# A decoder block on one Trainium2 core: the first token tile of the expert lookup is turned before its norm is known, and the norm is put in afterwards

## The chip, the cores and the metric

The kernel runs on one core of one Trainium2 chip. Its engines work side by side, each with its own instruction list, and meet at semaphores: TensorE (PE: matrix products and 128x128 transposes into the eight PSUM banks `pb`), VectorE (DVE), ScalarE (ACT), GpSimd (POOL, which here issues the gathers of expert rows), SyncE (SP, which issues the weight loads), and 16 DMA engines that carry out all transfers. The metric is the time of one execution on the device in microseconds (us), the median of several runs. Everything is in float32. A float32 product stands in the trace as two MATMUL records, a transpose as one.

## The reference, cut to what matters

The block has two halves on 256 tokens of 1024 channels. The first is token mixing: an input projection, sparse attention with three branches beside a convolution branch, a gated merge and an output projection. The second is the part that the change is in, a product-key expert layer. Per token tile of 128 tokens it is

```
x1   = x + rmsnorm(mix_out) * gate1              # end of the first half
h2   = rmsnorm(x1) * vec1 + vec2                 # vec1, vec2: scale and shift per channel
q    = h2 @ w_q                                  # 16 query halves of 128 columns
s    = q . sub_keys                              # 128 scores per half
s1,s2 = top 16 of each of the two halves of a head; their 256 sums, top 16 of them
w    = softmax of the 16 sums
y    = sum over 8 heads x 16 experts of w * gelu(h2 . u[e]) * v[e]
out  = x1 + rmsnorm(y) * gate2
```

`rmsnorm(x1)` is x1 divided by the root of its mean square, one number per token. It stands in front of a linear map. So `q = (x1*vec1 @ w_q + root * (vec2 @ w_q)) / root`, with the root per token.

Each token needs 128 experts, each a row of 8 KB (u and v together): 256 gathers of 128 rows, 1 MB each, 268 MB in all. Nothing can be gathered before the first index is known, which needs the norm, the queries and the scores of the first head of the first tile.

## The kernel before, in words

The order of every engine is written out by hand. The part around the change begins when attention is done.

- TensorE multiplies the attention output of tile 0 by its weights, then the merged tile 0 by the output weights (`out_part(0, k)`, line 798). While ACT and DVE work out the two norms of tile 0 (`first_norms` in both), it fills the time with the attention output product of tile 1: `attention_out_half(1, j)`, line 732, one j at a time, eight products of 128 columns each. Three of the eight stand before the transposes of tile 0, five behind the first scores.
- `h2_transposes(0)` (line 806) turns the normed rows `h2` into PSUM banks 2 and 3. DVE (line 1407) and ACT (line 1078) take four 128x128 blocks each out of PSUM, with scale and shift per channel, into `h2T`. `query_columns(0)` and `(1)` (line 847) and `subkey_scores(0)` and `(1)` (line 830) follow. ACT copies queries (line 1120) and scores (line 1109) out of PSUM.
- DVE's `first_unit` (from line 1541) finds the best expert of every token (its index at line 1549), then the next seven (line 1533). POOL starts the first gather on the former and the second on the latter.
- `merged(q)` (lines 1372 and 1374) is DVE's gated merge of two columns of tiles of the attention output. It frees the PSUM bank that `attention_out_half` wants two pairs later, so `attention_out_half(1, 4)` waits for `merged(4)` and `attention_out_half(1, 6)` for `merged(5)`.
- The gathers (line 525) go into 12, later 16 places in SBUF. Gather 10 waits for the last `out_part(1, k)`. From gather 12 on, each waits until TensorE has used the row that stood in its place (`expert_chunk`, line 818, four rows at a time, with the scale matrices of line 1104).
- TensorE's remaining queries and scores, and the output projection of tile 1, stand between these; `token_norms(1)` on DVE and its squares on ACT make the norm of tile 1, which the third chunk's place in ACT's list stands behind.

Of the kernel before, what the change touches and what calls it, by code (L numbers as in the profile page):

```python
# [190 lines left out]
def build(nc, a, out):  # L191
    ctx = ExitStack()
    with ctx:
# [59 lines left out]
        junk = sc[:, 0:1024]  # L253
        tmp = pair[:, D:2 * D]
# [277 lines left out]
        def _(pe):  # L532
# [191 lines left out]
            def attention_out_half(t, j):  # L724
# [4 lines left out]
                if side == 0 and MERGE_BANK_BEFORE[q] >= 0:  # L729
                    pe.wait_ge(v_m, MERGE_BANK_BEFORE[q] + 1)  # L730
                for k in range(DT):
                    last = mm(pb[:, MERGE_BANK[q], side * P:(side + 1) * P], tile_at[SLOT[tile]][:, k * P:(k + 1) * P],  # L732
                              hT[:, k, t * P:(t + 1) * P], start=(k == 0), stop=(k == DT - 1))
                last.then_inc(ring_used if t else p_ao, 1)
# [67 lines left out]
            def h2_transposes(t):  # L802
                for j in range(DT):
                    if j % 4 == 0:
                        pe.wait_ge(v_h2, 4 if t else 1 + j // 4)
                    last = nc.tensor.transpose(pb[:, OUT_BANK[t] + j // 4, (j % 4) * P:(j % 4 + 1) * P],
                                               h2[:, t, j * P:(j + 1) * P], ident[:, :])
# [26 lines left out]
            def query_columns(i):  # L834
# [6 lines left out]
                pe.wait_ge(ring_in[SLOT[T_WQ + m]], 16 * TURN[T_WQ + m])  # L841
                for k in range(DT):
                    if ts[0] and k % 4 == 0:
                        pe.wait_ge(a_h2T, DT // 2 + k // 4 + 1)
                    elif ts[0] == 0:
                        pe.wait_ge(a_h2T if k >= 4 else v_h2T, k % 4 + 1)
                    last = mm(pb[:, i % 2, 0:P], tile_at[SLOT[T_WQ + m]][:, k * P:(k + 1) * P],  # L847
                              h2T[:, k, ts[0] * P:(ts[0] + 1) * P], start=(k == 0), stop=(k == DT - 1))
# [8 lines left out]
            for j in range(3):  # L857
                attention_out_half(1, j)
            h2_transposes(0)
            pe.wait_ge(sub_in, 16)  # L860
            query_columns(0)
            query_columns(1)
            subkey_scores(0)
            subkey_scores(1)
            for j in range(3, DT):
                attention_out_half(1, j)
# [14 lines left out]
            h2_transposes(1)  # L881
            pe.wait_ge(a_h2T, DT // 2 + 2)
# [13 lines left out]
        def _(act):  # L896
# [153 lines left out]
            def first_norms():  # L1050
# [9 lines left out]
                root(2, TT + 2, 4)  # L1060

# [13 lines left out]
            def first_h2_out():  # L1075
                act.wait_ge(p_h2T, 2)
                for j in range(DT // 2, DT):
# [624 lines left out]
```

## Time and profile before

| what | us |
|---|---|
| median of 3 runs | 1042.84 (1042.38 to 1042.88) |
| the profiled execution | 1042.01 |
| its span in the profile | 1040.3 |
| TensorE busy | 919.8 (88%) |
| VectorE busy | 731.4 (70%) |
| ScalarE busy | 294.0 (28%) |
| GpSimd busy | 330.9 (32%) |
| mean granted TensorE clock | 0.97 |
| the gather queue (292.59 MB) | 69.0% of 16 engines' span |

Times in the profile count from the start of its span. The profiled execution took 1.7 us more than its span and 0.83 us less than the median of the runs. "Busy" of TensorE hides short waits, since the end of each product is modelled; the start times of the first instruction of each kind are better for that.

### The profile page before, as it was taken

To read this page: it belongs to the slowest core of one execution; us is meant where nothing else is said; L and a number is where in the kernel's file an instruction comes from. 1 tells how busy PE (TensorE), PEld (TensorE's weight loads), DVE (VectorE), ACT (ScalarE), POOL (GpSimd) and SP (SyncE) were. 2 spreads that over 40 slices of the span, in tenths; PEclk is the share of its full clock that TensorE was granted. 3 is DMA by queue.
4 is the path that set the end of the run, shared out by engine and by line. 5 is a ranking of instruction groups with operands and counts; after the bars stand their busy time and mean duration, and the time that the engine had idled before them with its cause. 6 is when DMAs were issued, how large, how long until landed. Compare 5 with 4: busy or idle time off the path is not lost.

```text
span 1040.3 us, 11468 instructions
## 1 busy us (share of the span) xinstructions
PE 919.8 (88%) x3509; PEld 555.8 (53%) x3509; DVE 731.4 (70%) x1933; ACT 294.0 (28%) x813; POOL 330.9 (32%) x327
## 2 busy tenths in 40 slices
PE   8999999999999999999999877878597687887876
PEld 6788888887646675556565333323233232333332
DVE  6699799664574277966867766866777777677454
ACT  4211122265474123322322221221412212212222
POOL 0100002011000044344534745445354444445420
PEclk9999999999999999999999989998999988999999
DMA  9977947888105669999999999999999999999994
GB/s 364 403 262 202 368 158 293 328 326 146 65 19 194 272 255 422 403 399 422 421 421 421 421 423 423 422 423 424 421 423 424 421 424 423 422 424 422 422 423 166
DMA packets 63148, 361.94 MB, mean 348 GB/s; under 512 B 7484, under 2 KB 8140, under 8 KB 30062
## 3 DMA queue, kind: packets, MB, share of 16 engines
q0 software_dynamic: 43136, 292.59, 69.0%
q1 hardware_dynamic: 19950, 68.61, 17.9%
q8 instruction: 29, 0.48, 0.2%
q14 instruction: 33, 0.27, 0.1%
HBM read 359.58 MB, written 1.59 MB: 347 GB/s over the span
## 4 chain that ended last, share of the span: by engine, by line
PE 55%; DMA 33%; DVE 5%; ACT 3%; SPq 2%; issue 1%; POOL 1%; POOLq 0%; ACTq 0%; DVEq 0%
DMA arena<-in_peer_uv,idx 21%; PE pb L562 20%; PE pb L818 18%; DMA ring<-in_peer_uv,idx 11%; PE pb L732 3%; PE pb L798 3%; PE pb L679 2%; PE pb L847 2%; DVE arena L1512 2%; DMA arena<-in_w_ada 2%; PE pb L742 2%; PE pb L597 1%; PE pb L702 1%; POOL arena L525 1%; ACT sig L1104 1%
## 5 line engine op out<-in xcount | busy, mean ns | idle before, releaser
L818 PE MATMUL pb<-arena,sig 128*128 128x512 f32 x416 | 195.2, 621 | 28.6 <-ACT sig L1104 28.6
L562 PE MATMUL pb<-hT,ring 128*128 128x256 f32 x752 | 162.8, 379 | 0.5 <-ACT arena L923 0.5
L818 PE MATMUL pb<-ring,sig 128*128 128x512 f32 x288 | 137.5, 621 | 25.6 <-ACT sig L1104 25.6
L525 POOL DMA_INDIRECT arena<-in_peer_uv,idx x104 | 121.0, 1163 | 116.7 <-PE pb L818 91.1
L1512 DVE CUSTOM_DVE_ANT_0 arena<-arena,sig 128x1024 f32<-128x1024 f32 x104 | 124.4, 1224 | 44.7 <-DMA arena<-in_peer_uv,idx 44.2
L562 PEld LDWEIGHTS pb<-hT,ring 128*128 128x128 f32 x752 | 142.8, 190 | 21.0 <-ACT arena L923 1.7
L818 PEld LDWEIGHTS pb<-arena,sig 128*128 128x128 f32 x416 | 81.4, 199 | 135.8 <-issue 135.6
L1101 ACT ACTIVATE gl<-dot 128x4 f32<-128x4 f32 (+1 forms) x73 | 14.9, 205 | 386.1 <-DVE dot L1512 353.4
L1512 DVE CUSTOM_DVE_ANT_0 ring<-ring,sig 128x1024 f32<-128x1024 f32 x72 | 87.5, 1224 | 34.4 <-DMA ring<-in_peer_uv,idx 33.9
L818 PEld LDWEIGHTS pb<-ring,sig 128*128 128x128 f32 x288 | 56.7, 202 | 102.3 <-issue 102.1
L525 POOL DMA_INDIRECT ring<-in_peer_uv,idx x72 | 82.5, 1146 | 87.6 <-PE pb L818 77.8
L818 PE MATMUL pb<-qk,sig 128*128 128x512 f32 x160 | 82.5, 654 | 28.4 <-ACT sig L1104 28.4
L1232 DVE SCALAR_TENSOR_TENSOR y<-arena,cols,y x240 | 95.2, 481 | 0.0
L1104 ACT ACTIVATE sig<-ident,cf 128x128 f32<-128x128 f32 x256 | 82.8, 390 | 16.7 <-DVE cf L1516 16.7
L525 POOL DMA_INDIRECT qk<-in_peer_uv,idx x40 | 48.2, 1205 | 121.4 <-PE pb L818 71.1
L1512 DVE CUSTOM_DVE_ANT_0 qk<-qk,sig 128x1024 f32<-128x1024 f32 x40 | 49.5, 1236 | 29.7 <-DMA qk<-in_peer_uv,idx 29.2
L476 POOL DMA_DIRECT2D arena<-in_w_ada x32 | 17.1, 540 | 165.1 <-DVE modst L1180 129.2
L818 PEld LDWEIGHTS pb<-qk,sig 128*128 128x128 f32 x160 | 31.4, 203 | 70.2 <-issue 70.1
L1180 DVE CUSTOM_DVE_ANT_0 arena<-arena,sc 128x1024 f32<-128x1024 f32 x32 | 37.8, 1221 | 8.5 <-DMA arena<-in_w_ada 7.9
L818 PE MATMUL pb<-pair,sig 128*128 128x512 f32 x44 | 21.8, 619 | 18.2 <-ACT sig L1104 18.2
L818 PE MATMUL pb<-hT,sig 128*128 128x512 f32 x72 | 35.5, 617 | 0.4 <-ACT sig L1104 0.4
L1323 DVE CUSTOM_DVE_ANT_0 pair<-pb,arena 128x128 f32<-128x128 f32 (+1 forms) x64 | 20.2, 353 | 21.1 <-PE pb L679 19.9
(319 smaller groups left out, 1220.2 us busy)
## 6 DMA issues: line engine op xcount, KB each, us to landing
ring<-in_w_stream SPq DMA_DIRECT2D x79, 512.0 KB, 7.0
arena<-in_w_ada POOLq DMA_DIRECT2D x32, 512.0 KB, 11.0
arena<-in_w_ada SPq DMA_DIRECT2D x12, 512.0 KB, 11.8
arena<-in_w_stream SPq DMA_DIRECT2D x8, 512.0 KB, 7.4
arena<-in_w1k SPq DMA_DIRECT2D x6, 512.0 KB, 8.2
more<-in_w_stream SPq DMA_DIRECT2D x5, 512.0 KB, 12.5
sig<-in_w_ada SPq DMA_DIRECT2D x4, 512.0 KB, 15.0
more<-in_w1v POOLq DMA_DIRECT2D x1, 2048.0 KB, 18.7
```

Of the source, the lines that this page charges most:

```text
L525: nc.gpsimd.indirect_dma_start(out=rowat[PLACE[n]], out_offset=None, in_=a["peer_uv"], in_offset=bass.IndirectOffsetOnAxis(ap=idx[:, c, e: ...
L562: last = mm(pb[:, bank, 0:SEQ], w[:, k * P:(k + 1) * P], src[:, k, :], start=(k == 0), stop=(k == DT - 1))
L679: mm(pb[:, n % 2, 0:2 * keys], qT[0:DQK, h, tt * P:(tt + 1) * P], kT[0:DQK, g, 1:3, 0:keys], start=True, stop=True).then_inc(p_s, 1)
L732: last = mm(pb[:, MERGE_BANK[q], side * P:(side + 1) * P], tile_at[SLOT[tile]][:, k * P:(k + 1) * P], hT[:, k, t * P:(t + 1) * P], start=( ...
L742: last = mm(pb[:, 4, 0:SEQ], ring[:, SLOT[T_CO + j], k * P:(k + 1) * P], y[:, k, :], start=(k == 0), stop=(k == DT - 1))
L798: last = mm(pb[:, OUT_BANK[t] + hf, :], y[:, k, t * P:(t + 1) * P], tile_at[SLOT[tile]][:, hf * 512:(hf + 1) * 512], start=(k == 0), stop= ...
L818: last = mm(pb[:, 4 + 2 * t + hf, :], diag[:, c % DEEP, e, :], rowat[PLACE[n]][:, D + hf * 512:D + (hf + 1) * 512], start=(i == 0 and e == ...
L847: last = mm(pb[:, i % 2, 0:P], tile_at[SLOT[T_WQ + m]][:, k * P:(k + 1) * P], h2T[:, k, ts[0] * P:(ts[0] + 1) * P], start=(k == 0), stop=( ...
L1104: fn(diag[:, b, s, :], ident[:, :], ACT.Copy, scale=cf[:, b, s:s + 1]).then_inc(a_dg, 1)
L1180: V_.tensor_tensor_reduce(out=w[:, s, :], in0=w[:, s, :], in1=cact, scale=1.0, scalar=0.0, op0=ALU.mult, op1=ALU.add, accum_out=modst[:, s ...
L1232: ins = V_.scalar_tensor_tensor(out=y[:, j, :], in0=upad[:, j, k:k + SEQ], scalar=w, in1=y[:, j, :], op0=ALU.mult, op1=ALU.add)
L1512: V_.tensor_tensor_reduce(out=u, in0=u, in1=h2[:, c // CPT, :], scale=1.0, scalar=0.0, op0=ALU.mult, op1=ALU.add, accum_out=dot[:, c % DEE ...
```

## The change

For token tile 0 alone:

- the transposes take the rows of `x` (the x1 above) without the norm, as soon as each half of them is written; DVE multiplies by `vec1` while it takes them out of PSUM, four blocks in one instruction, ACT takes no part in it;
- a 129th column of `h2T` holds 1024 times the shift `vec2` (ACT writes it at the end of attention), so the first two query products are 129 columns wide;
- ACT writes a diagonal matrix with the roots (`stdd`, 128x128), and one product with the matrix `ones` (all 1/1024) spreads them over the partitions in bank 7;
- DVE adds root times the extra column to each of the two queries, and ACT multiplies the scores by the reciprocal root as it copies them;
- the normed rows are turned a second time, behind the first scores, for all later query products; ACT takes all eight blocks out of PSUM;
- one and a half `attention_out_half(1, j)` stand before the first transposes instead of three; the other half of it follows the scores, and the other six the second transposes;
- `merged(4)` moves from before `first_unit` to behind its first seven further indices.

```diff
@@ TensorE
-            for j in range(3):
-                attention_out_half(1, j)
-            h2_transposes(0)
+            attention_out_half(1, 0)
+            attention_out_half(1, 1, range(0, 4))
+            turned_into(OUT_BANK[0], x[:, 0, :], v_x2, lambda b: b + 1)
             pe.wait_ge(sub_in, 16)
+            pe.wait_ge(a_h2T, 1)
             query_columns(0)
+            pe.wait_ge(a_z, DT + 1)
+            mm(pb[:, 7, 0:P], ones[:, :], stdd, start=True, stop=True).then_inc(p_rev, 1)
             query_columns(1)
             subkey_scores(0)
             subkey_scores(1)
-            for j in range(3, DT):
+            attention_out_half(1, 1, range(4, DT))
+            pe.wait_ge(a_s, 2)
+            turned_into(OUT_BANK[0], h2[:, 0, :], v_h2, lambda b: b + 1)
+            for j in range(2, DT):
                 attention_out_half(1, j)
@@ query_columns
+                wide = P + 1 if i < 2 else P
+                    if i < 2 and k % 4 == 0:
+                        pe.wait_ge(v_h2T, k // 4 + 1)
@@ ScalarE
+            fn(h2T[:, :, P:P + 1], vec4[:, 2, :].unsqueeze(2), ACT.Copy, scale=float(D)).then_inc(a_h2T, 1)
...
                 root(2, TT + 2, 4)
+                act.wait_ge(a_std, 3)
+                fn(stdd, ident[:, :], ACT.Copy, scale=std[:, 4:5]).then_inc(a_z, 1)
...
+                if i < 2:
+                    fn(ssb[:, 0, m, :], pb[:, 2 + i, 0:NK], ACT.Copy, scale=rstd[:, 4:5]).then_inc(a_s, 1)
+                    return
...
+                    if i < 2:
+                        fn(query[:, i, 0:P + 1], pb[:, i, 0:P + 1], ACT.Copy).then_inc(a_hv, 1)
+                        return
...
             first_norms()
-            first_h2_out()
             query_out(0)
             query_out(1)
             score_out(0)
             score_out(1)
+            first_h2_out()
@@ VectorE
-                root_bias(2)
+                for b in range(2):
+                    dve.wait_ge(p_h2T, b + 1)
+                    V_.tensor_tensor(h2T[:, 4 * b:4 * b + 4, 0:P], pb[:, OUT_BANK[0] + b, :].rearrange("p (j t) -> p j t", j=4),
+                                     vec4[:, 1, 4 * b:4 * b + 4].unsqueeze(2).broadcast_to((P, 4, P)), ALU.mult
+                                     ).then_inc(v_h2T, 1)
+                    if b == 0:
+                        root_bias(2)
...
-                dve.wait_ge(p_h2T, 1)
-                for j in range(DT // 2):
-                    V_.tensor_scalar(h2T[:, j, 0:P], pb[:, OUT_BANK[0], j * P:(j + 1) * P],
-                                     vec4[:, 1, j:j + 1], vec4[:, 2, j:j + 1], ALU.mult, ALU.add).then_inc(v_h2T, 1)
+                dve.wait_ge(p_rev, 2)
+                for i in range(2):
+                    dve.wait_ge(a_hv, i + 2)
+                    V_.scalar_tensor_tensor(out=query[:, i, 0:P], in0=pb[:, 7, 0:P], scalar=query[:, i, P:P + 1],
+                                            in1=query[:, i, 0:P], op0=ALU.mult, op1=ALU.add).then_inc(a_q, 1)
...
             first_norms()
-            merged(DT // 2)
...
                 dve.wait_ge(v_first, 2)
+                merged(DT // 2)
                 merged(DT // 2 + 1)
```

TensorE's list from the output projection of tile 0 (line 798) to that of tile 1, before. L732 is the attention output, L806 the transposes, L847 the queries, L830 the scores; a count is of products, each two records in the trace but for the transposes.

```order
L798 MATMUL pb<-arena,y 128x512 x16
L732 MATMUL pb<-hT,ring 128x128 x24
L806 MATMUL pb<-ident,sig 128x128 x8
L847 MATMUL pb<-qk,spare 128x128 x16
L830 MATMUL pb<-qk 128x128 x2
L732 MATMUL pb<-hT,ring 128x128 x40
L798 MATMUL pb<-arena,y 128x512 x8
```

The same stretch of TensorE's list in the changed kernel (line numbers are its own: L800 for 798, L733 for 732, L808 for 806, L852 for 847, L832 for 830; L869 is the product that spreads the roots).

```order
L800 MATMUL pb<-arena,y 128x512 x16
L733 MATMUL pb<-hT,ring 128x128 x12
L808 MATMUL pb<-ident,x 128x128 x8
L852 MATMUL pb<-qk,spare 128x129 x8
L869 MATMUL pb<-sc,ones 128x128
L852 MATMUL pb<-qk,spare 128x129 x8
L832 MATMUL pb<-qk 128x128 x2
L733 MATMUL pb<-hT,ring 128x128 x4
L808 MATMUL pb<-ident,sig 128x128 x8
L733 MATMUL pb<-hT,ring 128x128 x48
L800 MATMUL pb<-arena,y 128x512 x8
```

Twelve of the 24 products ahead of the transposes now stand behind the scores; eight transposes and one product are new.

VectorE's list from the second half of x to the first search, before (L1397 writes x, L1382 the bias of the root, L1407 takes blocks out of PSUM, L1372 and L1374 are `merged`, L1541 the first search):

```order
L1397 SCALAR_TENSOR_TENSOR x<-sc,rstd,x 128x512 x2
L1382 TENSOR_SCALAR bias<-parts 128x1
L1402 RECIPROCAL rstd<-std 128x1
L1404 TENSOR_SCALAR sig<-x,rstd 128x512 x2
L1407 TENSOR_SCALAR qk<-pb,vec 128x128 x4
L1372 TENSOR_TENSOR stdc<-pb,sig 128x256
L1374 TENSOR_TENSOR y<-stdc,arena 128x2x128
L1541 MAX v<-sc 128x8 x2
```

And in the changed kernel (L1418 for 1397, L1403 for 1382, L1431 for 1404, L1569 for 1541; L1422 is the multiplication by the scale, L1435 adds the shift to a query):

```order
L1418 SCALAR_TENSOR_TENSOR x<-sc,rstd,x 128x512 x2
L1422 TENSOR_TENSOR qk<-pb,vec 128x4x128
L1403 TENSOR_SCALAR bias<-parts 128x1
L1422 TENSOR_TENSOR qk<-pb,vec 128x4x128
L1429 RECIPROCAL rstd<-std 128x1
L1431 TENSOR_SCALAR sig<-x,rstd 128x512 x2
L1435 SCALAR_TENSOR_TENSOR qk<-pb,qk 128x128 x2
L1569 MAX v<-sc 128x8 x2
```

The bias of the root now stands behind one of the two multiplications, and `merged(4)` has gone from here to a place 15 instructions further on, directly ahead of `merged(5)`.

## Rows read from the trace of the kernel before

**Rows 1.** The page's chain that ended last, shares of the span by engine.

```profile
PE 55%; DMA 33%; DVE 5%; ACT 3%; SPq 2%; issue 1%; POOL 1%; POOLq 0%; ACTq 0%; DVEq 0%
```

**Rows 2.** Chain in order of time (start, length, what), 362 to 605 us.

```profile
362.89 0.42 DVE qk L1407
363.31 0.14 issue
...
367.84 0.49 PE pb L830 x2
...
404.42 0.28 ACT qk L1120
...
566.23 6.88 PE pb L818 x16
...
573.37 12.90 DMA arena<-in_peer_uv,idx
```

**Rows 3.** PE timeline (start, length, engine, line, operands, records, idle before).

```profile
356.89 5.52 PE L732 MATMUL pb<-hT,ring 128*128 128x128 f32 x48
362.25 1.04 PE L806 MATMUL pb<-ident,sig 128*128 128x128 f32 x8
363.44 4.03 PE L847 MATMUL pb<-qk,spare 128*128 128x128 f32 x32 [0.16 <-DVE qk L1407]
367.31 1.02 PE L830 MATMUL pb<-qk 128*128 128x128 f32 x4
368.17 9.40 PE L732 MATMUL pb<-hT,ring 128*128 128x128 f32 x80
377.40 7.03 PE L798 MATMUL pb<-arena,y 128*128 128x512 f32 x16
384.27 1.95 PE L847 MATMUL pb<-qk,V 128*128 128x128 f32 x16
386.06 1.95 PE L847 MATMUL pb<-qk,pair 128*128 128x128 f32 x16
```

**Rows 4.** ACT timeline.

```profile
361.00 0.29 ACT L1047 ACTIVATE std<-parts,bias 128x1 f32<-128x1 f32 x1
...
367.51 0.28 ACT L1120 ACTIVATE qk<-pb 128x128 f32<-128x128 f32 x1 [1.51 <-PE pb L847]
```

**Rows 5.** DVE timeline.

```profile
357.81 0.69 DVE L1391 TENSOR_TENSOR sc<-pb,sc 128x512 f32<-128x512 f32 x1 [6.02 <-ACT sc L1053]
...
358.73 1.41 DVE L1397 SCALAR_TENSOR_TENSOR x<-sc,rstd,x 128x512 f32<-128x512 f32 x2
...
362.89 1.36 DVE L1407 TENSOR_SCALAR qk<-pb,vec 128x128 f32<-128x128 f32 x4 [0.41 <-PE pb L806]
...
368.77 0.49 DVE L1541 MAX8 v<-sc 128x8 f32<-128x128 f32 x2 [3.73 <-ACT sc L1109]
...
373.25 0.42 DVE L1374 TENSOR_TENSOR y<-stdc,arena 128x256 f32<-128x256 f32 x1
```

**Rows 6.** POOL timeline: gathers 0 and 24.

```profile
371.33 1.00 POOL L525 DMA_INDIRECT qk<-in_peer_uv,idx  x1 [46.68 <-DVE idx L1549]
...
435.81 1.47 POOL L525 DMA_INDIRECT qk<-in_peer_uv,idx  x1 [5.97 <-PE pb L818]
```

**Rows 7.** Windows: stretch, length, busy of PE, PEld, DVE, ACT, POOL, clock, DMA share, GB/s.

```profile
400.00:420.00 20.00, 16.91 (x83) 10.87 (x81) 13.69 (x24) 9.73 (x24) 8.38 (x8) 1.00 1.02 423
...
600.00:620.00 20.00, 14.87 (x32) 6.31 (x31) 13.61 (x39) 2.66 (x10) 10.53 (x9) 0.93 1.02 424
```

**Rows 8.** Windows of 1 us: two dips and the end of the gathers.

```profile
437.00:438.00 1.00, 1.00 (x4) 0.43 (x3) 1.00 (x3) 0.00 (x0) 0.70 (x2) 1.00 0.64 246
...
452.00:453.00 1.00, 1.00 (x12) 1.00 (x11) 0.61 (x4) 0.32 (x1) 0.91 (x1) 1.00 0.87 270
...
1023.00:1024.00 1.00, 1.00 (x4) 0.25 (x2) 0.82 (x2) 0.09 (x1) 0.00 (x0) 1.00 0.33 139
...
1028.00:1029.00 1.00, 1.00 (x3) 0.19 (x1) 0.74 (x2) 0.20 (x1) 0.00 (x0) 1.00 0.06 25
```

More of the change, by code:

```diff
@@ L253, in build @@
         junk = sc[:, 0:1024]
+        stdd = sc[:, 512:512 + P]
         tmp = pair[:, D:2 * D]
@@ L722, in values, with attention_out_half @@
                         last.then_inc(p_o, 1)
-            def attention_out_half(t, j):
+            def attention_out_half(t, j, ks=range(DT)):
                 tile = T_AO + j
@@ L728, in attention_out_half @@
                 q, side = divmod(t * DT + j, 2)
-                if side == 0 and MERGE_BANK_BEFORE[q] >= 0:
+                if side == 0 and MERGE_BANK_BEFORE[q] >= 0 and 0 in ks:
                     pe.wait_ge(v_m, MERGE_BANK_BEFORE[q] + 1)
-                for k in range(DT):
+                for k in ks:
                     last = mm(pb[:, MERGE_BANK[q], side * P:(side + 1) * P], tile_at[SLOT[tile]][:, k * P:(k + 1) * P],
                               hT[:, k, t * P:(t + 1) * P], start=(k == 0), stop=(k == DT - 1))
-                last.then_inc(ring_used if t else p_ao, 1)
+                if DT - 1 in ks:
+                    last.then_inc(ring_used if t else p_ao, 1)
             def conv_pieces(n):
@@ L800, in out_part, with turned_into @@
                 return last
-            def h2_transposes(t):
+            def turned_into(bank, src, ready, count):
                 for j in range(DT):
                     if j % 4 == 0:
-                        pe.wait_ge(v_h2, 4 if t else 1 + j // 4)
-                    last = nc.tensor.transpose(pb[:, OUT_BANK[t] + j // 4, (j % 4) * P:(j % 4 + 1) * P],
-                                               h2[:, t, j * P:(j + 1) * P], ident[:, :])
+                        pe.wait_ge(ready, count(j // 4))
+                    last = nc.tensor.transpose(pb[:, bank + j // 4, (j % 4) * P:(j % 4 + 1) * P],
+                                               src[:, j * P:(j + 1) * P], ident[:, :])
                     if j % 4 == 3:
@@ L841, in query_columns @@
                 pe.wait_ge(ring_in[SLOT[T_WQ + m]], 16 * TURN[T_WQ + m])
+                wide = P + 1 if i < 2 else P
                 for k in range(DT):
[L843 to L848, printed above, removed]
+                    if i < 2 and k % 4 == 0:
+                        pe.wait_ge(v_h2T, k // 4 + 1)
+                    elif ts[0] and k % 4 == 0:
+                        pe.wait_ge(a_h2T, 1 + DT + k // 4 + 1)
+                    elif i >= 2 and ts[0] == 0:
+                        pe.wait_ge(a_h2T, 1 + k + 1)
+                    last = mm(pb[:, i % 2, 0:wide], tile_at[SLOT[T_WQ + m]][:, k * P:(k + 1) * P],
+                              h2T[:, k, ts[0] * P:ts[0] * P + wide], start=(k == 0), stop=(k == DT - 1))
                 last.then_inc(ring_used if ts[0] else p_q, 1)
@@ L880, in _ @@
             subkey_scores(5)
-            h2_transposes(1)
-            pe.wait_ge(a_h2T, DT // 2 + 2)
+            turned_into(OUT_BANK[1], h2[:, 1, :], v_h2, lambda b: 4)
+            pe.wait_ge(a_h2T, 1 + DT + 2)
             query_columns(6)
@@ L1075, in first_h2_out @@
             def first_h2_out():
-                act.wait_ge(p_h2T, 2)
-                for j in range(DT // 2, DT):
-                    fn(h2T[:, j, 0:P], pb[:, OUT_BANK[0] + 1, (j % 4) * P:(j % 4 + 1) * P], ACT.Identity,
+                act.wait_ge(p_q, 2)
+                for j in range(DT):
+                    act.wait_ge(p_h2T, 3 + j // 4)
+                    fn(h2T[:, j, 0:P], pb[:, OUT_BANK[0] + j // 4, (j % 4) * P:(j % 4 + 1) * P], ACT.Identity,
                        scale=vec4[:, 1, j:j + 1], bias=vec4[:, 2, j:j + 1]).then_inc(a_h2T, 1)
@@ L1082, in h2_out @@
                 for b in range(2):
-                    act.wait_ge(p_h2T, 2 * t + b + 1)
+                    act.wait_ge(p_h2T, 2 * t + 2 + b + 1)
                     fn(h2T[:, 4 * b:4 * b + 4, t * P:(t + 1) * P], pb[:, OUT_BANK[t] + b, :].rearrange("p (a t) -> p a t", a=4),
```

1 line of the change is left out of this document (added).

## The prediction

> **What bounds the kernel now.** I read the chain that ended last first. TensorE holds 55% of it and DMA 33% [rows 1], and in order of time these are two stretches and no mixture: up to 573 us the pieces are TensorE's, with short visits to DVE and ACT, and from 573.37 the pieces are gathers that somebody waits for, 12.90 us the first [rows 2]. Then I read the DMA share in windows. It is 1.02 both at 400 and at 600 us [rows 7], so during TensorE's stretch the gathers already run at full rate, 423 and 424 GB/s. One gather of 1.05 MB is 2.48 us of that stream. The end of the kernel is therefore the last byte of 256 gathers plus a short tail, and the question is what fixes where the stream stands: its start, or the last place where it ran dry.
>
> It starts with gather 0, which POOL issues at 371.33 [rows 6], on an index that comes 2.56 us after DVE's first search at 368.77 [rows 5]. It runs dry again, in part, at 437 (share 0.64, 246 GB/s) and around 452 (0.87, 270 GB/s) [rows 8]. There POOL had stood idle 5.97 us before gather 24, released by TensorE's use of an older row [rows 6]: TensorE's position decides when the places come free. So a start that is earlier helps only those DMA engines that did not run dry at 437 to 455, and a TensorE that is later moves the others' resumption with it.
>
> **The change part by part.** I lay both orders out from 356.89, where the attention output of tile 1 starts, to 377.40, where the output projection of tile 1 starts [rows 3].
>
> Prices. Attention output: 48 records from 356.89 to 362.25, 0.112 each [rows 3]. Queries without a wait: 16 records from 384.27 to 386.06, 0.112 each [rows 3]. Eight transposes: I take 0.9, the 1.04 of their row [rows 3] less what each row shows beyond its successor's start (0.16 for the first row). Work before: 128 records of attention output 14.30, transposes 0.9, 32 query records 3.58, four score records 0.45, together 19.2. The stretch lasts 20.5, so 1.3 are waits: about 0.3 ahead of the queries, 0.3 inside them (DVE's four blocks at 0.34), 0.4 at the second scores, 0.3 for `merged(5)`, which ends at 373.67 [rows 5] while TensorE comes to `attention_out_half(1, 6)` at about 373.5.
>
> Work after: the same, plus eight transposes 0.9, plus the spreading product 0.22, plus one column in 128 on 32 records, 0.03. Together 20.4.
>
> Waits after, one by one. TensorE's 24 records end at 359.57; the first half of x is there at about 359.4, the second at 360.14 [rows 5]. The first four transposes end at 360.01, and the next start at 360.14 + 0.14 (from DVE's end to TensorE's start, as at 363.31 [rows 2]): a wait of 0.3. DVE's multiplication can start 0.64 after the first transpose, as 362.89 stands to 362.25 [rows 3, 5], so at 360.21. The trace has no such instruction; the nearest is a product of 512 columns out of PSUM, 0.69 [rows 5], and four separate blocks at 0.34 bound it at 1.36 from above. I take 0.69: done 360.90, queries start 361.03, a wait of 0.3 and another 0.1 of getting going. The second multiplication ends at 361.7, before the fifth product of the query needs it. The bias of the root, moved behind the first multiplication, ends at 361.05, and the root that started at 361.00 [rows 4] starts 0.1 later; the diagonal (0.28, as ACT's copy of 128 columns [rows 4]) ends by 361.8. Query 0 ends at 362.93, so the root is hidden, with 1.1 to spare. Product to 363.15, query 1 to 364.96.
>
> From there a step is added to the path: ACT copies query 1 from 365.16 (0.20 after TensorE's next start, as 367.51 to 367.31 [rows 3, 4]) to 365.44, DVE adds the shift in 0.34, as one block of 128 columns (bounds 0.21, half of a 256-column instruction, and 0.70, half of the two of the same kind on 512 columns [rows 5]), done 365.81, and the second scores start at 365.87: 0.7 of waiting behind scores 0. Before, this was 0.3. DVE's first search stands 0.93 behind the start of the second scores (367.84 to 368.77 [rows 2, 5]), so it starts at 366.80, 1.97 earlier than before. Gather 0 is issued at 369.36.
>
> TensorE then does the other half of j = 1, eight transposes and j = 2, 3, and reaches `attention_out_half(1, 4)` at 371.55. This waits for `merged(4)`, which the change has put behind the further indices. Its end lies as far behind the first search as `merged(5)`'s did before, 373.67 - 368.77 = 4.90, so 371.70. Cost 0.2; the wait for `merged(5)` goes, since that now ends at 372.6 and is wanted at 375.3. Waits after: 0.3 + 0.4 + 0.7 + 0.1 + 0.2 = 1.7. The output projection starts at 356.89 + 20.4 + 1.7 = about 378.9 instead of 377.40: **TensorE is 1.5 us later**, 1.2 of it work and 0.3 to 0.4 waits.
>
> ACT's eight copies of blocks (0.28 each [rows 4], 2.3 in all) lie behind the scores, where ACT waits for DVE's first unit; if that cover were gone they would cost those 2.3. DVE does the rest of `first_unit` about 1.1 earlier and then waits. Nothing between 378.9 and 404.42 gives TensorE time back: it is busy without a break, and the visit to ACT at 404.42 [rows 2] hangs on TensorE's own query. All of that moves by 1.5, and so do the releases of places from gather 10 on, gather 24 among them (435.81 to 437.3).
>
> Sum: stream resumed 1.5 later, after that full rate to the end as before. 1040.3 + 1.5 = 1041.8 of span, 1043.5 as an execution against its own 1042.01, and 1042.84 + 1.5 = **1044.3 us** against the median, which lies 0.83 above the profiled execution.
>
> **A rule that speaks against this reading.** At the very end the DMA share is 0.33 at 1023 and 0.06 at 1028 [rows 8]: 0.06 is one engine of sixteen, which is six microseconds behind the rest, and the last gathers wait for it. If that engine was as far behind at 437, it did not run dry there, and its end follows the start of the stream. The Trainium skill, "DMA: Bandwidth & Descriptors", section "Latency and other measured facts", says that engines 7 and 15 are usually slower than the others when GpSimd writes the descriptors. By that rule the lagging engine lags from the start, and this is the second rival; the trace agrees with it at the end, and does not show the lag at 437.
>
> **Rivals.**
> 1. The last engine never ran dry. For it: the tail [rows 8], and the share at 437 that falls to 0.64 and not to 0. Against it: the lag may have grown later, since no window shows it early. The end then moves with gather 0, -1.97: 1040.9. In between, gathers released 1.5 later can stop it in part; half way is 1042.
> 2. Slower than the forecast, one mechanism: the chain DVE to TensorE to ACT to DVE to TensorE in front of the second scores is d longer than reckoned. TensorE has nothing placed there, and `merged(4)` stands d later too, so d goes to TensorE in full. From d = 0.6 on it is over 0.2%. Its largest part is bounded: the multiplication at 1.36 for 0.69, and the added shift at 0.70 for 0.34, make d = 1.0, 1045.3. For it: each hand-over is an assumption. Against: all but two instructions have a row.
> 3. TensorE's clock falls in the emptier stretch. Before, the stretch from 400 kept 1.00 with 16.91 of 20 us busy, while that from 600 went to 0.93 with 14.87 [rows 7]; the changed stretch has some 18 of 20 busy. One fall as at 600 is 1.4 of 20 us lost: 1045.7. The Trainium skill, "TensorE: Matmul & The Clock Gate", section "Part 4: PE-mode transpose", says that transposes do not count as busy for the clock; by that rule the eight new ones make this likelier, but the stretch with the old eight stayed at full clock, as 80 records in 9.23 behind them show (368.17 to 377.40 [rows 3], with the 0.3 of waiting).
> 4. The change does not do what it says, so that the first index comes no earlier. It would need 2 us more in the same chain, more than rival 2's bounds.
>
> **How the numbers follow.** Forecast 0.57; rival 1 0.23; rival 2 0.14; rival 3 0.05; rival 4 0.01. Forecast's own range by its bounds: d from -0.2 to 0.6, and the stream's margin at the dips up to 0.7, 1043.4 to 1044.9. The range of 8 in 10 goes down into rival 1 and up to rival 2: 1041.0 to 1045.3. A difference of 0.2%, 2.1 us, is about what a measurement of this kernel can tell. The forecast is inside it, and so is most of rival 1 (-1.97 is at the edge; I give 0.08 beyond it). Beyond on the other side are rivals 2 and 3 and a corner of the forecast: 0.18. Same: 0.74.
>
> **What the changed profile would show.** The first search at about 366.8 and gather 0 at 369.4; the output projection of tile 1 at 378.9; a wait of 0.7 before the second scores. Gather 24 about 1.5 later than 435.81. If gather 0 is 2 earlier, TensorE 1.5 later and the end is earlier than before, rival 1 is right and my choice of what fixes the stream is wrong. If TensorE is more than 2.1 later at 378, rival 2. A clock under 1.00 between 355 and 380 is rival 3.

## The result and the profile after

| kernel | median of its runs, us | lowest to highest | runs |
|---|---|---|---|
| before | 1042.68 | 1041.65 to 1043.93 | 21 |
| changed | 1043.89 | 1043.29 to 1045.09 | 21 |

The ratio is 1.0013, with a 95% interval of 1.0007 to 1.0019: the change costs 1.4 us (0.7 to 2.0), which is less than the 0.2% that the chances were given by. 1044.3 was predicted, from 1041.0 to 1045.3. The profiled execution of the changed kernel took 1044.69, its span 1043.0.

Its chain of waits has nearly the shares of before [rows 1], where PE had 55%, DMA 33% and ACT 3%:

```profile
PE 56%; DMA 32%; DVE 5%; ACT 2%; SPq 2%; issue 1%; POOL 1%; POOLq 0%; ACTq 0%; DVEq 0%
```

TensorE's timeline after (start, length, line, operands, records, idle before) answers to [rows 3]. L733 is the attention output, L808 the transposes, L852 the queries, L869 the spreading product, L832 the scores, L800 the output projection.

```profile
357.69 2.84 PE L733 MATMUL pb<-hT,ring 128*128 128x128 f32 x24
360.37 1.29 PE L808 MATMUL pb<-ident,x 128*128 128x128 f32 x8
361.88 2.02 PE L852 MATMUL pb<-qk,spare 128*128 128x129 f32 x16 [0.21 <-DVE qk L1422]
363.74 0.39 PE L869 MATMUL pb<-sc,ones 128*128 128x128 f32 x2
363.96 1.95 PE L852 MATMUL pb<-qk,spare 128*128 128x129 f32 x16
365.75 0.39 PE L832 MATMUL pb<-qk 128*128 128x128 f32 x2
366.67 0.49 PE L832 MATMUL pb<-qk 128*128 128x128 f32 x2 [0.53 <-DVE qk L1435]
367.00 1.06 PE L733 MATMUL pb<-hT,ring 128*128 128x128 f32 x8
367.89 1.04 PE L808 MATMUL pb<-ident,sig 128*128 128x128 f32 x8
368.76 11.28 PE L733 MATMUL pb<-hT,ring 128*128 128x128 f32 x96
379.88 7.03 PE L800 MATMUL pb<-arena,y 128*128 128x512 f32 x16
```

The stretch begins 0.80 later than before (357.69 for 356.89), and nothing that the change touches lies ahead of it; this start differs between the profiles of all kernels here, from 355.99 to 359.13. So every place below is counted from the start of this attention output: the output projection stands at 22.19, before at 20.51. TensorE is 1.68 later.

DVE's timeline after, for [rows 5]: the multiplication by the scale (L1422), the bias (L1403), the second added shift (L1435), the first search (L1569), `merged(4)` (the first L1393 and L1395) and the end of `merged(5)`.

```profile
361.04 0.69 DVE L1422 TENSOR_TENSOR qk<-pb,vec 128x512 f32<-128x512 f32 x1
361.65 0.14 DVE L1403 TENSOR_SCALAR bias<-parts 128x1 f32<-128x1 f32 x1
...
366.27 0.35 DVE L1435 SCALAR_TENSOR_TENSOR qk<-pb,qk 128x128 f32<-128x128 f32 x1 [1.59 <-ACT qk L1137]
367.67 0.49 DVE L1569 MAX8 v<-sc 128x8 f32<-128x128 f32 x2 [1.05 <-ACT sc L1125]
...
371.69 0.42 DVE L1393 TENSOR_TENSOR stdc<-pb,sig 128x256 f32<-128x256 f32 x1
372.15 0.42 DVE L1395 TENSOR_TENSOR y<-stdc,arena 128x256 f32<-128x256 f32 x1
...
373.07 0.42 DVE L1395 TENSOR_TENSOR y<-stdc,arena 128x256 f32<-128x256 f32 x1
```

POOL after, gathers 0, 10 and 24, for [rows 6]:

```profile
370.22 1.00 POOL L526 DMA_INDIRECT qk<-in_peer_uv,idx  x1 [44.77 <-DVE idx L1577]
...
398.48 1.17 POOL L526 DMA_INDIRECT arena<-in_peer_uv,idx  x1 [8.45 <-PE pb L800]
...
438.29 1.49 POOL L526 DMA_INDIRECT qk<-in_peer_uv,idx  x1 [5.97 <-PE pb L820]
```

and gather 10 of the kernel before:

```profile
396.00 0.94 POOL L525 DMA_INDIRECT arena<-in_peer_uv,idx  x1 [5.83 <-PE pb L798]
```

Gather 3 waits for TensorE's attention output in both kernels. Before, then after:

```profile
376.50 0.94 POOL L525 DMA_INDIRECT ring<-in_peer_uv,idx  x1 [0.75 <-PE pb L732]
```

```profile
378.97 0.95 POOL L526 DMA_INDIRECT ring<-in_peer_uv,idx  x1 [2.15 <-PE pb L733]
```

Counted from the attention output, gather 0 is issued at 12.53 instead of 14.44, **1.91 earlier**, and gather 24 at 80.60 instead of 78.92, **1.68 later**. What the stream makes of the two, in windows (length, busy of PE, PEld, DVE, ACT, POOL, clock, DMA share, GB/s). The first three start 14, 20 and 40 us behind the start of the attention output in both kernels. Before:

```profile
370.89:376.89 6.00, 5.96 (x54) 5.77 (x53) 5.62 (x19) 0.00 (x0) 3.81 (x4) 1.00 0.63 205
376.89:382.89 6.00, 6.00 (x20) 2.99 (x19) 5.52 (x23) 0.70 (x2) 2.42 (x3) 1.00 0.98 389
396.89:404.89 8.00, 7.49 (x30) 4.19 (x28) 6.25 (x13) 0.37 (x2) 6.48 (x6) 1.00 1.02 424
...
370.00:460.00 90.00, 85.96 (x366) 53.45 (x365) 72.01 (x206) 24.96 (x67) 39.97 (x35) 1.00 0.96 389
```

After:

```profile
371.69:377.69 6.00, 5.87 (x53) 5.68 (x52) 5.72 (x16) 1.10 (x1) 2.84 (x2) 1.00 0.95 324
377.69:383.69 6.00, 6.00 (x31) 3.90 (x30) 5.52 (x21) 1.66 (x3) 2.82 (x3) 1.00 0.97 330
397.69:405.69 8.00, 8.00 (x25) 3.93 (x24) 7.39 (x16) 0.00 (x0) 5.99 (x5) 1.00 0.88 311
...
370.00:460.00 90.00, 85.86 (x381) 54.78 (x380) 69.35 (x197) 27.70 (x72) 39.09 (x33) 1.00 0.96 376
```

and, for the clock over the changed stretch and for the dip that was known before:

```profile
355.00:380.00 25.00, 24.12 (x190) 21.72 (x189) 16.75 (x58) 8.49 (x22) 4.79 (x4) 1.00 0.38 134
...
439.00:440.00 1.00, 1.00 (x3) 0.38 (x2) 1.00 (x1) 0.00 (x0) 0.78 (x1) 1.00 0.59 242
```

The reader is to see a head start that is spent in two steps. In the first window 0.71 MB more have moved than before (324 less 205 GB/s, times 6 us). In the second window half of that is lost again (330 for 389 GB/s, 0.35 MB). The reason is in the kernel: the places of the first gathers are not all free when the stream starts. Gathers 1 to 4 wait for the third, fifth, seventh and eighth `attention_out_half(1, j)`. So gather 3 is issued 1.67 later than before (21.28 for 19.61 behind the start of the attention output), although gather 0 is 1.91 earlier, and gather 9 stands where it stood (31.40 for 31.31). The second step is gather 10, which is 1.68 later (40.79 for 39.11): in the third window, where the stream ran at full rate before, 0.90 MB are lost (311 for 424 GB/s, times 8 us). The dip at 437 stands at 439 [rows 8]. From 370 to 460 us 13 GB/s times 90 us = 1.17 MB are missing, 2.8 us of a stream of 423 GB/s. The spans differ by 2.7: 0.8 of it from ahead of the stretch, the rest from the change.

### The profile page after: what moved, and what is told of

Same layout as the page of the kernel before. It is cut to its first block, busy times and chain, and to the rows that moved or that the text cites. A ratio compares the mean times of both kernels' runs of the same rounds, so it can differ in the third digit from the quotient of the medians.

```text
span 1043.0 us, 11499 instructions
## 1 busy us (share of the span) xinstructions
PE 925.5 (89%) x3519; PEld 558.8 (54%) x3519; DVE 732.1 (70%) x1933; ACT 296.2 (28%) x819; POOL 332.5 (32%) x327
## 4 chain that ended last, share of the span: by engine, by line
PE 56%; DMA 32%; DVE 5%; ACT 2%; SPq 2%; issue 1%; POOL 1%; POOLq 0%; ACTq 0%; DVEq 0%
DMA ring<-in_peer_uv,idx 25%; PE pb L820 20%; PE pb L563 20%; DMA arena<-in_peer_uv,idx 6%; PE pb L800 3%; PE pb L733 2%; PE pb L680 2%; PE pb L852 2%; DMA arena<-in_w_ada 2%; PE pb L744 2%; PE pb L598 1%; PE pb L703 1%; DVE ring L1540 1%; POOL ring L526 1%; PE pb L693 1%
## 5 line engine op out<-in xcount | busy, mean ns | idle before, releaser
L820 PE MATMUL pb<-ring,sig 128*128 128x512 f32 x288 | 138.3, 627 | 22.1 <-ACT sig L1119 22.1
L526 POOL DMA_INDIRECT ring<-in_peer_uv,idx x72 | 86.9, 1207 | 89.1 <-PE pb L820 77.7
L526 POOL DMA_INDIRECT qk<-in_peer_uv,idx x40 | 45.9, 1148 | 119.7 <-PE pb L820 71.0
```

Of the source, the lines that this page charges most:

```text
L526: nc.gpsimd.indirect_dma_start(out=rowat[PLACE[n]], out_offset=None, in_=a["peer_uv"], in_offset=bass.IndirectOffsetOnAxis(ap=idx[:, c, e: ...
L820: last = mm(pb[:, 4 + 2 * t + hf, :], diag[:, c % DEEP, e, :], rowat[PLACE[n]][:, D + hf * 512:D + (hf + 1) * 512], start=(i == 0 and e == ...
```

## The experiments

Four theories went into them. **A**: TensorE's place, by which the gathers' places come free, sets the end. **B**: the start of the stream (gather 0) sets it. **C**: the wider products or the clock cost the time. **D**, formed on the way: both bound the stream and the later one counts. The profile after speaks against B alone (1.91 earlier start, later end) and C (clock 1.00 from 355 to 380, 129 columns in 0.112 a record as before).

Places are from the start of the attention output of tile 1, in the one profiled execution of each kernel, as differences to the kernel before. The end is the ratio less one, in us of 1042.6; its interval is the ratio's, mostly 0.9 to either side.

| kernel | gather 0 | gather 3 | output projection | gather 24 | median, us (before beside it) | ratio | end |
|---|---|---|---|---|---|---|---|
| changed | -1.91 | +1.67 | +1.68 | +1.68 | 1043.89 (1042.68) | 1.0013 [1.0007, 1.0019] | +1.4 |
| late_start | +1.31 | +0.91 | +0.09 | +0.09 | 1042.07 (1042.41) | 0.9997 [0.9988, 1.0006] | -0.3 |
| late_start_4 | +5.24 | +3.90 | +0.02 | +1.35 | 1046.57 (1042.25) | 1.0040 [1.0026, 1.0054] | +4.2 |
| pe_later | 0.00 | +3.62 | +3.63 | +3.64 | 1045.58 (1042.41) | 1.0030 [1.0020, 1.0041] | +3.1 |
| before_filled | +0.10 | +0.95 | -1.32 | -1.32 | 1042.52 (1042.41) | 1.0002 [0.9993, 1.0011] | +0.2 |
| before_filled_2 | +0.09 | -0.35 | -1.33 | -0.95 | 1041.20 (1042.25) | 0.9988 [0.9979, 0.9997] | -1.3 |
| before_filled_2_late | +1.40 | +0.92 | -1.33 | -0.95 | 1041.71 (1042.44) | 0.9992 [0.9983, 1.0001] | -0.8 |
| after_filled | -1.91 | +1.05 | +1.06 | +1.07 | 1043.44 (1042.41) | 1.0011 [1.0002, 1.0020] | +1.1 |
| after_no_second | -1.91 | +1.66 | +1.67 | +1.68 | 1044.01 (1042.25) | 1.0013 [1.0004, 1.0022] | +1.4 |
| after_no_second_banks | -1.92 | +0.39 | +0.40 | +0.41 | 1042.50 (1042.44) | 1.0002 [0.9993, 1.0011] | +0.2 |
| after_filled_2 | -1.92 | +0.37 | +0.38 | +0.39 | 1042.59 (1042.44) | 1.0002 [0.9993, 1.0011] | +0.2 |

### The two bounds by themselves: late_start, pe_later, late_start_4

```diff
@@ GpSimd, gather 0 (late_start: 7, late_start_4: 22)
                     g.wait_ge(v_first, 1)
+                    for _ in range(7):
+                        g_ch.link(nc.gpsimd.memset(dly[:, :], 0.0))
@@ TensorE, kernel before (pe_later)
             subkey_scores(1)
+            for _ in range(36):
+                nc.tensor.transpose(pb[:, 7, 0:P], ident[:, :], ident[:, :])
```

> The kernel before, with seven chained POOL memsets (about 2 us) between the first index and gather 0; nothing else is changed. Theory A (where TensorE stands when it frees the places of gathers 24 to 31 fixes the end; the start of the stream does not): 0.0 us, at most 0.3, and TensorE's output projection of tile 1 still starts 20.5 us after its attention output of tile 1. Theory B (the DMA engine that ends last never runs dry, so the end follows gather 0): +2.0 us.

> The kernel before, with 36 more 128x128 transposes of the identity into an unused PSUM bank on TensorE, behind the first two scores: 3.9 us of TensorE's time by 0.109 a transpose, with gather 0 where it was. Theory A: +3.9 us in the end, less what the wait for merged(5) (0.3) hides, so +3.6. Theory B: gather 0 does not move, so 0, or +2 at most once the places come so late that the last engine runs dry as well. Theory C (it is the changed kernel's clock or its wider products that cost, not TensorE's place): 0.

TensorE's added work (its timeline in pe_later):

```profile
367.27 4.09 PE L866 MATMUL pb<-ident 128*128 128x128 f32 x36
371.20 9.10 PE L732 MATMUL pb<-hT,ring 128*128 128x128 f32 x80
```

and the window over it:

```profile
367.00:372.00 5.00, 5.00 (x46) 5.00 (x47) 3.61 (x20) 1.68 (x3) 1.01 (x1) 1.00 0.00 0
```

and gather 3 of pe_later:

```profile
379.22 0.95 POOL L525 DMA_INDIRECT ring<-in_peer_uv,idx  x1 [3.01 <-PE pb L732]
```

The seven memsets moved gather 0 by 1.31 and not by the 2 us expected, and that cost nothing that can be measured (-1.3 to +0.6). 3.63 later on TensorE, with gather 0 unmoved, cost 3.1 (2.1 to 4.3). So gather 0 does not set the end, and TensorE's place does; B falls in this form. But pe_later also has gathers 3 to 5 3.6 later, since they wait for the attention output. It does not tell by which of TensorE's releases the end moves. The larger step at the start followed:

> The kernel before with 22 chained POOL memsets instead of 7 ahead of gather 0: 22 x 0.19 = 4.1 us by the 1.3 that seven of them took in late_start. TensorE's own order is untouched until the first expert rows are wanted. Theory A alone: 0, or up to +1 by way of the first four expert rows, which then land after DVE wants them. Theory B: +4. Theory D: between, 4.1 less the slack of the last engine at the dips, +1 to +3.

Windows of late_start_4:

```profile
430.00:460.00 30.00, 29.63 (x116) 18.64 (x115) 20.71 (x57) 6.97 (x23) 13.62 (x11) 1.00 1.01 420
```

With the start 5.24 later the stretch of the dips runs at 420 GB/s, where the kernel before has

```profile
430.00:460.00 30.00, 30.00 (x106) 17.94 (x107) 20.61 (x56) 6.32 (x22) 11.62 (x11) 1.00 0.97 384
```

The 22 memsets moved gather 0 by 5.24, for 4.1 expected. The places wait for the stream now, not the stream for the places, and the end is 4.2 later (2.7 to 5.6). That is more than A gives (0 to +1, or 1.35 by gather 24), and it is the number of B; D's +1 to +3 only touches the interval. So there is a second bound, as in D, but not of the size expected. It is no clean measure of the margin, since DVE and TensorE also waited for late rows (gather 24 is 1.35 later).

### TensorE earlier: before_filled, before_filled_2, before_filled_2_late

All three put products of the attention output into the waits of the kernel before. `before_filled` also takes `merged(5)` ahead of the seven further indices; `before_filled_2` leaves it, and gives the last pairs other banks instead. Query 2 and query 3 use those banks next, so TensorE waits for the last two `merged` ahead of them.

```diff
@@ TensorE
             h2_transposes(0)
+            attention_out_half(1, 3, range(0, 3))
             query_columns(0)
             query_columns(1)
             subkey_scores(0)
+            attention_out_half(1, 3, range(3, 5))
             subkey_scores(1)
-            for j in range(3, DT):
+            attention_out_half(1, 3, range(5, DT))
+            for j in range(4, DT):
                 attention_out_half(1, j)
@@ VectorE, before_filled alone
+                merged(DT // 2 + 1)
                 ch.link(V_.tensor_copy(block8[:, :].rearrange("p (a b) -> p a b", a=8), sub))
...
-                merged(DT // 2 + 1)
@@ before_filled_2 alone
-MERGE_BANK = [4, 0, 1, 5] + [4, 5] * 2
+MERGE_BANK = [4, 0, 1, 5] + [4, 5, 0, 1]
...
+            pe.wait_ge(v_m, 7)
             query_columns(2)
+            pe.wait_ge(v_m, 8)
             query_columns(3)
@@ before_filled_2_late: before_filled_2 with the seven memsets of late_start
```

> The kernel before, with products of the attention output of tile 1 in its waits: three ahead of the queries, two between the two scores, and merged(5) right behind the first index so that attention_out_half(1, 6) doesn't wait. No instruction is added. Theory A: TensorE's 1.3 us of waits between the attention output and the output projection of tile 1 shrink to 0.2 to 0.4, the end comes 0.9 to 1.1 us earlier (1041.7). Theory B: gather 0 comes 0.1 later, so no gain, +0.1.

A miss: TensorE is 1.32 earlier, as wanted, and the end does not move. Its windows show what did change:

```profile
430.00:460.00 30.00, 30.00 (x110) 17.85 (x109) 20.64 (x56) 6.54 (x23) 14.84 (x12) 1.00 1.01 420
...
1016.00:1024.00 8.00, 7.48 (x18) 2.99 (x17) 4.79 (x11) 1.81 (x6) 0.00 (x0) 1.00 0.68 283
1024.00:1032.00 8.00, 6.47 (x14) 2.03 (x12) 4.41 (x12) 2.09 (x8) 0.00 (x0) 1.00 0.04 18
```

and the same end in the kernel before:

```profile
1016.00:1024.00 8.00, 7.47 (x18) 2.87 (x16) 4.57 (x11) 1.90 (x7) 0.00 (x0) 1.00 0.86 357
1024.00:1032.00 8.00, 6.18 (x13) 2.04 (x12) 4.34 (x10) 2.27 (x8) 0.00 (x0) 1.00 0.06 24
```

The dips are gone, and the bulk of the transfers ends 1.4 us earlier (0.86 less 0.68, times 8 us). But the share of 0.04 to 0.06 behind it, one engine of sixteen, ends no earlier. A reading that would fit is that this engine, being behind the others, does not run dry when they do, so that filling the dips gives it nothing; that is not shown, since no row tells the engines apart. Gather 1 came 1.04 later here (17.18 for 16.14), since the wanted indices stood behind `merged(5)`, and gathers 2 to 5 came 1.90, 0.95, 0.86 and 0.86 later.

> The kernel before with the same five products in its waits as in before_filled, but merged(5) where it was (in before_filled it had put off gather 1 by 1.0 us), and the last four halves of the attention output of tile 1 in PSUM banks 4, 5, 0 and 1, so that none of them waits for merged(5). TensorE reaches the output projection of tile 1 about 1.3 us earlier, gathers 0 and 1 are where they were. Theory A alone (TensorE's place): the end 1.2 earlier, 1041.2. Theory D (A and B each set a bound and the later one counts; the kernel before is near both): 0 to -0.5, since the stream starts no earlier.

With gather 1 in its old place (16.24) the same five products bring 1.3 us (0.3 to 2.2): the fastest kernel of this study. It is the kernel before with another order on TensorE, and without the change. Its windows, to be read against those of `before_filled`:

```profile
430.00:460.00 30.00, 30.00 (x106) 17.72 (x105) 20.56 (x57) 6.41 (x22) 14.08 (x11) 1.00 1.01 396
...
1016.00:1024.00 8.00, 7.47 (x18) 2.84 (x16) 4.47 (x11) 1.99 (x7) 0.00 (x0) 1.00 0.81 338
```

Part of the dips is still there (396 GB/s for 420), the bulk ends only 0.4 earlier (0.86 less 0.81, times 8 us), and yet this is the kernel that gained. So the dips of the mean rate are no measure of the gain. The number is theory A's (-1.2); D's 0 to -0.5 is reached by the interval alone.

> before_filled_2 with seven chained memsets of 128x128 in POOL's list ahead of gather 0, as in late_start: gather 0 comes 1.3 later with TensorE still 1.3 earlier than in the kernel before. If TensorE's place alone set the end, the gain of before_filled_2 stays: -1.0 against before. If both bound the stream and the later one counts, the start is now the later: -0.2 to +0.3 against before, as in before_filled where gather 1 was 1.0 later. If the start alone set it, +1.3, which late_start has spoken against.

Its windows:

```profile
430.00:460.00 30.00, 30.00 (x105) 17.75 (x104) 20.66 (x57) 6.49 (x22) 14.06 (x11) 1.00 1.01 421
...
1016.00:1024.00 8.00, 8.00 (x20) 3.47 (x20) 4.78 (x10) 1.81 (x6) 0.00 (x0) 1.00 0.77 322
```

Again no dip there and an early bulk, as in `before_filled`. The end of -0.8 (-1.8 to +0.1) lies between the two expectations, and the interval holds both, so the time alone decides nothing. From gather 1 on the gathers stand within 0.1 of those of `before_filled`, up to gather 5 (gather 1 at 17.15, gather 3 at 20.53).

### The changed kernel: what makes TensorE late

`after_filled` puts the four late products of `attention_out_half(1, 1)` into the waits and `merged(4)` directly behind the first index.

```diff
@@ TensorE
-            turned_into(OUT_BANK[0], x[:, 0, :], v_x2, lambda b: b + 1)
+            turned_into(OUT_BANK[0], x[:, 0, :], v_x2, lambda b: b + 1,
+                        lambda: attention_out_half(1, 1, range(4, 5)))
+            attention_out_half(1, 1, range(5, 6))
...
             subkey_scores(0)
+            attention_out_half(1, 1, range(6, DT))
             subkey_scores(1)
-            attention_out_half(1, 1, range(4, DT))
@@ VectorE
+                merged(DT // 2)
                 ch.link(V_.tensor_copy(block8[:, :].rearrange("p (a b) -> p a b", a=8), sub))
```

> The changed kernel, with the four products of attention_out_half(1, 1) that it has behind the scores put one by one into its waits (one between the two halves of the first transposes, one ahead of the queries, two between the scores), and merged(4) right behind the first index. Gather 0 stays 2 us earlier than in the kernel before. Theory A: the changed kernel's 1.7 us of waits fall by 1.1, so it ends 0.1 to 0.4 us later than the kernel before (1042.9) and 1.0 earlier than the changed kernel. Theory B: as the changed kernel, or, against the kernel before, -2 us were it true of the last engine.

Of the waits that were filled, 0.46 came back at the next place, since ACT's copy of the scores has to leave the banks before the second transposes (TensorE's timeline):

```profile
367.00 1.09 PE L810 MATMUL pb<-ident,sig 128*128 128x128 f32 x8 [0.46 <-ACT sc L1129]
```

0.6 was gained on TensorE, for 1.1 expected; the end moved by less than the interval.

`after_no_second` leaves out the second eight transposes and the wait ahead of them (ACT and DVE count two transposes fewer in their waits, which is not shown). The later queries of tile 0 then come from rows without their norm, so its gathers can fetch other experts than they should; their number and size stay.

```diff
-            pe.wait_ge(a_s, 2)
-            turned_into(OUT_BANK[0], h2[:, 0, :], v_h2, lambda b: b + 1)
             for j in range(2, DT):
                 attention_out_half(1, j)
```

> The changed kernel without the second eight transposes of tile 0 and without the wait for the scores ahead of them; ACT still makes its eight copies, of the rows that were turned first, so the later queries of tile 0 are computed from rows without their norm. Theory A: TensorE 0.9 to 1.0 us earlier than in the changed kernel, the end likewise, +0.3 to +0.4 against the kernel before. Theory B: no change against the changed kernel, +1.2. Theory C (the 129-column products or the spreading product are what costs): +1.2.

A miss, and the most telling run. By its time alone (+1.4) it would speak for B or C; the trace says why it does not. 0.9 of work is gone and TensorE is not earlier at all (+1.67 for +1.68):

```profile
374.06 7.41 PE L733 MATMUL pb<-hT,ring 128*128 128x128 f32 x64 [1.00 <-DVE y L1393]
381.31 4.03 PE L800 MATMUL pb<-arena,y 128*128 128x512 f32 x9
```

A wait of 1.00 for `merged(4)` stands where the transposes were. `after_no_second_banks` takes it away by the banks:

```diff
-MERGE_BANK = [4, 0, 1, 5] + [4, 5] * 2
+MERGE_BANK = [4, 0, 1, 5] + [4, 5, 0, 1]
@@ TensorE, as in before_filled_2
+            pe.wait_ge(v_m, 7)
             query_columns(2)
+            pe.wait_ge(v_m, 8)
             query_columns(3)
```

> after_no_second with another order of banks, so that attention_out_half(1, 4) and (1, 6) use banks that merged(0 to 3) freed long before and do not wait for merged(4) and merged(5). As in after_no_second the queries of tile 0 behind the first two come from rows without the norm. If the wait for merged(4) was what took the place of the removed transposes, TensorE comes to the output projection of tile 1 at 21.1 to 21.3 behind its attention output (22.18 without the banks, 20.51 in the kernel before) with no wait above 0.2 behind the first scores, and the end lies 1.0 to 1.1 earlier than that of after_no_second, 0.4 to 0.7 over the kernel before. If something else held TensorE there, 22.2 stays and the end +1.3 to +1.7. If the start of the stream set the end, about -2 against before in either case.

```profile
365.54 11.78 PE L733 MATMUL pb<-hT,ring 128*128 128x128 f32 x104
377.15 5.32 PE L800 MATMUL pb<-arena,y 128*128 128x512 f32 x12
```

104 records without a wait. TensorE is 1.27 earlier than without the banks, a little more than the 1.0 expected, and the end is 1.1 earlier by the two ratios, each of which is good to 0.9. Together the two traces show that `merged(4)` set TensorE's place in the changed kernel and that the transposes stood in its shadow. C falls too: the wider products and the spreading product are all there, and the end is at +0.2 (-0.7 to +1.1).

`after_filled_2` is the whole computation with the products in the waits, the banks, and all of `attention_out_half(1, 2)` ahead of the second transposes.

```diff
@@ with the edits of after_filled on TensorE and the banks; VectorE as in the changed kernel
+            attention_out_half(1, 2)
             pe.wait_ge(a_s, 2)
             turned_into(OUT_BANK[0], h2[:, 0, :], v_h2, lambda b: b + 1)
-            for j in range(2, DT):
+            for j in range(3, DT):
                 attention_out_half(1, j)
```

> The changed kernel with products of the attention output placed in its waits (one between the two halves of the first transposes, one behind them, two between the first scores, all of AO(1, 2) ahead of the second transposes), with the other order of banks, and merged(4) where the change put it. The work is the same 20.4 as in the changed kernel; the waits come down from 1.8 to about 0.5. TensorE reaches the output projection 20.9 to 21.1 behind its attention output (22.19 in the changed kernel), and if TensorE's place sets the end it comes 0.9 to 1.3 earlier than that of the changed kernel, +0.1 to +0.5 against before. If the start of the stream set it, -2 against before.

```profile
369.50 9.10 PE L733 MATMUL pb<-hT,ring 128*128 128x128 f32 x80
378.43 4.03 PE L800 MATMUL pb<-arena,y 128*128 128x512 f32 x9
```

A hit: 20.89 from the attention output, 1.3 better than the changed kernel, and the time of the kernel before to within 0.9. With the first gather 1.92 earlier and TensorE 0.4 later, the change then costs nothing and brings nothing that can be measured. But the fair partner of this kernel is `before_filled_2`, the kernel before with the same kind of filling. Against that, TensorE is 1.71 later and the end 1.5 by the two ratios, so good placing helps both kernels alike and does not pay for the change.

## Why the prediction was right

**What fixes the stream.** Right, where TensorE is late, and not the whole of it. Seven kernels have gather 24 later than before and a start that is at most 1.31 later. In the order of gather 24 (0.1, 0.4, 0.4, 1.1, 1.7, 1.7, 3.6) their ends are -0.3, 0.2, 0.2, 1.1, 1.4, 1.4 and 3.1: nearly one for one, whether gather 0 is 1.9 earlier (five of them) or not. The start is a second bound: 5.24 later at gather 0 cost 4.2 in late_start_4.

**Which release.** The prediction let places come free by TensorE "from gather 10 on", and gather 24 stand for them. Gathers 3 to 5 hang on TensorE as well, and in the seven kernels they move with it (gather 3 by 0.91, 0.37, 0.39, 1.05, 1.67, 1.66 and 3.62 in the same order). So the row of kernels shows that TensorE's place counts, and not that it counts by gather 24; gather 10 orders all seven as well (it moves with gather 24 to 0.01), and gather 3 six of them. Against gather 3 alone stand late_start, before_filled and before_filled_2_late, where it is 0.9 later at an end of -0.3, +0.2 and -0.8, while after_filled has 1.05 and +1.1. Those differences are about as large as the intervals.

**The places.** Less the 0.80 from ahead of the stretch, the first search is at 366.87 (predicted 366.8), gather 0 at 369.42 (369.4), the multiplications at 0.69 and 0.68 (0.69), the added shift at 0.35 (0.34), and the second scores start 0.70 behind the end of scores 0, as predicted (365.75 and two records of 0.112 to 366.67). The whole stretch is 22.19 for 20.4 + 1.7 = 22.1. TensorE and gather 24 are 1.68 later for 1.5 (the prediction rounded 1.6 down), the end 1.4 for 1.5.

**The terms that don't stand for themselves.** "**TensorE is 1.5 us later**, 1.2 of it work and 0.3 to 0.4 waits", with 0.9 for the second transposes and 0.2 for `merged(4)`. As a time both are right: TensorE comes to `attention_out_half(1, 4)` at 368.76 + 32 x 0.112 - 0.80 = 371.54 (371.55 predicted), and `merged(4)` ends at 372.15 + 0.42 - 0.80 = 371.77 (371.70). As a cause the first is wrong. `merged(4)` is the end of a chain on DVE that starts with the first search, and it comes at that time whatever TensorE does behind the scores. So 0.9 of transposes removed came back as a wait of 1.00 (after_no_second). The wait alone can bring no more than its own length, some 0.4 (the 96 records from 368.76 to 379.88 take 11.12, and 96 x 0.112 is 10.75), an estimate, since other banks without other edits were not run; both together brought 1.27 (after_no_second_banks), and the last 0.4 is the spreading product and the waits ahead of the scores. The prediction named the transposes as the largest part of the cost, where the later of two arrivals counts.

**Dips that were not named.** The prediction moved the known dips at 437 to 455 and kept "full rate" ahead of them. The losses come earlier. The first is at gathers 3 to 5, 330 GB/s for 389 in the second window. The second is at gather 10, 311 for 424 in the third. After the first, a lead of 0.36 MB is left, 0.9 us of the stream; gather 10 comes 1.68 later, which makes 2.5 us more to bridge, and 0.90 MB, 2.1 us, are lost. The sum of the prediction did not need these steps, so that it came out right says nothing for "full rate".

**The rivals.** Rival 1, the last DMA engine: its picture of the tail is true (before_filled shows it), its conclusion is not, since the end followed TensorE in the changed kernel and in pe_later. On the rule of the Trainium skill, "DMA: Bandwidth & Descriptors", section "Latency and other measured facts", that engines 7 and 15 are usually slower: the trace agrees in part: one of sixteen is last, and not two, by the share of 0.04 to 0.08 in the final microseconds of the gathers in each kernel; which one it is, no row here shows. Rival 2: d was about 0.1 and not 0.6. Rival 3: the clock stayed at 1.00 from 355 to 380, and under the 36 transposes of pe_later too. That transposes don't count as busy for the clock (the Trainium skill, "TensorE: Matmul & The Clock Gate", section "Part 4: PE-mode transpose") made no difference here; the trace does not agree with a fall from it. Rival 4: the first index came 1.91 earlier.

**Open.** How large the margin of the start is, and by which release TensorE's place counts. late_start and before_filled_2_late say that 1.3 at gather 0 cost less than their intervals of about 0.9 either way. before_filled has the gathers from 1 on in the same places as before_filled_2_late, gather 24 0.4 earlier, and ends at +0.2 for -0.8; the two intervals overlap, so this need be no contradiction. Whether the lagging engine is what makes the start a bound is not shown.

## What to carry to other kernels

When an instruction is added ahead of a wait on another engine's chain, don't add its length to the wait: work out when both arrive and take the later; then the cheap remedy can lie at the wait (here a list of PSUM banks) and not at the added work. A stream with a fixed number of places can be held at its start and at each release. Here a start 1.9 earlier was worth nothing, since the releases had not moved with it; look for the first gather that waits for a release, not only for the dips already there. The mean DMA share can mislead about the end: all dips filled brought nothing in before_filled, and a part of them filled came with 1.3 in before_filled_2, so read the last microseconds as well. And give the old kernel the same care as the new one before comparing them.

## What was not expected of the hardware

- One DMA engine of sixteen ends some 6 us behind the bulk (share 0.06 at 1028 [rows 8]), and 1.4 us off the bulk were nothing off the end (before_filled).
- 36 transposes of 128x128 in float32 took 0.109 us each (367.27 to 371.20 in pe_later) and left the granted clock at 1.00, the level of 2.4 GHz; one costs as much as one record of a float32 product (0.112).
- A DVE product of 128x512 out of PSUM with a scale spread over its last dimension took 0.69 (L1422), like the one without at L1391 [rows 5]: the spread cost nothing that shows here.
